# Two-block transformer kernel: tensor_tensor adds rewritten, the w_out load moved to another queue, and the output products of tiles 2 and 3 regrouped

## What was changed

Three things change. (1) VectorE's four adds for each of the chunks 12 to 23 of `ada` are written as `scalar_tensor_tensor` (times 1.0, then add; the diff shows the first). (2) The two DMAs of `w_out` (4 MB) leave SP's queue, where they stood ahead of `keysT` and of biases 4 to 7, and are issued by ScalarE in step 37 of the attention. (3) In the 28 steps the output products of tiles 2 and 3 stand one behind the other on TensorE in four separate banks; the queries of unit 1 come behind them at steps 17 and 18; VectorE adds tile 2 to `x` at steps 14 and 17 and tile 3 at step 27, behind the first indices; gathers 0 to 3 no longer wait for `h2` of all tiles, gather 4 does.

```diff
 def unit_steps(first, later):
-    return {**{first: 0}, **{LEAD + PERIOD * (u - 1) + later: u for u in range(1, 16)}}
+    return {first: 0, first + 16: 1, **{LEAD + PERIOD * (u - 1) + later: u for u in range(2, 16)}}
...
-QUERY_AT = {1: (0, range(0, 4)), 2: (0, range(4, 8)),
-            **{LEAD + PERIOD * (u - 1) + step: (u, (k,)) for u in range(1, 16) for k, step in enumerate((2, 3, 4, 6, 7, 8, 10, 11))}}
+QUERY_AT = {1: (0, range(0, 4)), 2: (0, range(4, 8)), 17: (1, range(0, 4)), 18: (1, range(4, 8)),
+            **{LEAD + PERIOD * (u - 1) + step: (u, (k,)) for u in range(2, 16) for k, step in enumerate((2, 3, 4, 6, 7, 8, 10, 11))}}
...
 def out_bank(i, half):
-    return (6 if i < 2 else 0) + (1 - i % 2 + half) % 2
+    return ((7, 6), (6, 7), (2, 3), (0, 1))[i][half]
...
 # SyncE
-            wout_v = a["w_out"].rearrange("(k p) n -> p k n", p=128)
             q.wait_ge(s["p_item"], 22)
-            for half in (0, 1):
-                e.dma_start(w_out[:, :, H[half]], wout_v[:, :, H[half]]).then_inc(s[f"d_wout{half}"], 16)
             for n in range(2):
                 e.dma_start(keysT[n], a["keysT"][:, 1024 * n:1024 * n + 1024]).then_inc(s["d_keys"], 16)
...
 # GpSimd, gathers
                 if n == 0:
                     q.wait_ge(s["p_out"], 8)
+                if n == 4:
                     q.wait_ge(s["v_h2"], 12)
...
 # TensorE
-                for i in (2, 3):
-                    step = t - 6 * (i - 2)
-                    if step == 3:
-                        mix_b(i)
-                    if 5 <= step < 9:
-                        project_out(i, (step - 5) // 2, range(4 * (step % 2 == 0), 4 * (step % 2 == 0) + 4))
+                if t == 3:
+                    mix_b(2)
+                    mix_b(3)
+                if 5 <= t < 13:
+                    project_out(2 + (t - 5) // 4, (t - 5) // 2 % 2, range(4 * (t % 2 == 0), 4 * (t % 2 == 0) + 4))
...
             def weighted_row(n):
+                if n == 0:
+                    q.wait_ge(s["v_x1"], 16)
...
 # ScalarE, attention loop
+                if u == 37:
+                    q.wait_ge(s["p_item"], 22)
+                    q.wait_ge(s["g_wlo"], 9)
+                    for half in (0, 1):
+                        e.dma_start(w_out[:, :, H[half]], ...).then_inc(s[f"d_wout{half}"], 16)
...
 # ScalarE, the 28 steps
-                for i in (2, 3):
-                    step = t - 6 * (i - 2)
-                    if step == 10:
-                        square_x(i)
-                    if step == 11:
-                        root_x(i)
+                if t in (18, 27):
+                    square_x(2 + t // 27)
+                    root_x(2 + t // 27)
...
 # VectorE, ada_adds
-                e.tensor_tensor(w[:, 0:4, :], w[:, 0:4, :], w[:, 4:8, :], ALU.add).then_inc(s["v_ada"], 1)
+                e.scalar_tensor_tensor(w[:, 0:4, :], w[:, 0:4, :], 1.0, w[:, 4:8, :], ALU.mult, ALU.add).then_inc(s["v_ada"], 1)
...
 # VectorE, the 28 steps
-                for i in (2, 3):
-                    step = t - 6 * (i - 2)
-                    if step == 4:
-                        mix_b(i)
-                    if step in (7, 9):
-                        add_out(i, (step - 7) // 2)
-                    if step == 13:
-                        norm2(i)
-                    if step == 14:
-                        shift2(i)
+                if t == 4:
+                    mix_b(2)
+                    mix_b(3)
+                if t in (14, 17):
+                    add_out(2, t // 17)
+                if t == 21:
+                    norm2(2)
+                    shift2(2)
+                if t == 27:
+                    add_out(3, 0)
+                    add_out(3, 1)
+                    norm2(3)
+                    shift2(3)
```

More of the change, by code:

```diff
@@ L639, in mix_b @@
                     q.wait_ge(s["v_mixA"], 3)
-                elif i == 2:
+                elif i == 1:
+                    q.wait_ge(s["v_x1"], 1)
+                else:
                     q.wait_ge(s["v_o"], 24)
-                else:
-                    q.wait_ge(s["v_x1"], 4 * (i - 1) + 1)
                 turn4(bank[mix_bank(i)], o[1][i], range(4)).then_inc(s["p_mixB"], 1)
@@ L651, in project_out @@
                     q.wait_ge(s["v_mixA"], 4)
[L652 to L655, removed]
+                elif half == 0 and i == 1:
+                    q.wait_ge(s["v_x1"], 3)
+                elif i == 2:
+                    q.wait_ge(s["v_s"], 2 * NU)
                 for k in ks:
@@ L1151, in _ @@
                     root(0, 4)
+                if u == 37:
+                    q.wait_ge(s["p_item"], 22)
+                    q.wait_ge(s["g_wlo"], 9)
+                    for half in (0, 1):
+                        e.dma_start(w_out[:, :, H[half]], a["w_out"].rearrange("(k p) n -> p k n", p=128)[:, :, H[half]]).then_inc(s[f"d_wout{half}"], 16)
                 if 39 <= u < 43:
@@ L1486, in ada_adds @@
                     q.wait_ge(s["g_mul"], (n - 12) // 2 + 1)
-                e.tensor_tensor(w[:, 0:4, :], w[:, 0:4, :], w[:, 4:8, :], ALU.add).then_inc(s["v_ada"], 1)
+                e.scalar_tensor_tensor(w[:, 0:4, :], w[:, 0:4, :], 1.0, w[:, 4:8, :], ALU.mult, ALU.add).then_inc(s["v_ada"], 1)
                 q.wait_ge(s["v_ada"], base + 1)
-                e.tensor_tensor(w[:, 0:2, :], w[:, 0:2, :], w[:, 2:4, :], ALU.add).then_inc(s["v_ada"], 1)
+                e.scalar_tensor_tensor(w[:, 0:2, :], w[:, 0:2, :], 1.0, w[:, 2:4, :], ALU.mult, ALU.add).then_inc(s["v_ada"], 1)
                 q.wait_ge(s["v_ada"], base + 2)
                 q.wait_ge(s["p_ada"], n - 1 if n > 13 else 12)
-                e.tensor_tensor(v, w[:, 0, :], w[:, 1, :], ALU.add).then_inc(s["v_ada"], 1)
+                e.scalar_tensor_tensor(v, w[:, 0, :], 1.0, w[:, 1, :], ALU.mult, ALU.add).then_inc(s["v_ada"], 1)
                 q.wait_ge(s["v_ada"], base + 3)
-                e.tensor_tensor(v[r:r + 1, :], v[r:r + 1, :], brow[p], ALU.add).then_inc(s["v_ada"], 1)
+                e.scalar_tensor_tensor(v[r:r + 1, :], v[r:r + 1, :], 1.0, brow[p], ALU.mult, ALU.add).then_inc(s["v_ada"], 1)
             def ada_columns(n):
```

## The computation

```python
ada = silu(c) @ w_ada + b_ada                       # 6 vectors of 1024: shift, scale, gate, twice
h = rms_norm(x, g1) * (1 + scale1) + shift1
o_a, o_b = windowed_gqa(h @ w_in ...), neighbourhood_attention(...)
mixed = concat(rms_norm(o_a), rms_norm(o_b))
x = x + gate1 * (mixed @ w_out)                     # w_out is 1024 x 1024
h2 = rms_norm(x, g2) * (1 + scale2) + shift2
# PEER: queries, two top-16 lists a head, top 16 of their 256 sums: 128 experts a token
idx = choose(h2 @ w_query, sub_keys)
z = einsum('td,thkd->thk', h2, u_experts[idx])
x = x + gate2 * einsum('thk,thkd->td', gelu(z) * softmax(scores), v_experts[idx])
```

## Where the time went without the edit

| | us |
|---|---|
| time, median of 3 runs | 2375.43 (2372.8 to 2375.44) |
| the profiled execution's time; its span | 2379.11; 2377.1 |
| first and last start of a gather of `ring` | 400.2; 1713.8 |
| DMA engines busy in 400 to 1716 | 1.01 of the stretch, 414 GB/s |
| VectorE add of halves (L1487), 128x1024, undisturbed; scalar_tensor_tensor of the same size (L1646) | 1.22; 1.28 |
| VectorE busy in the adds of chunks 12 to 23, 12 of each: L1487, L1489, L1492, L1494 | 17.9, 12.6, 16.9, 14.8 |
| four k of an output product on TensorE (L658, 8 passes) | 3.60 |
| multiply and add of one half to `x` on VectorE (L1636, L1638) | 0.69 each |
| `norm2` and `shift2` of a tile on VectorE (L1646, L1651) | 1.28 and 1.22 |
| sorting on VectorE from L1738 to the first indices (L1766) | 392.89 to 399.94 |
| queries of unit 1 ready, ScalarE's copy (L1182); exponentials of the first gates (L1198) | 388.46; 394.55 |
| first dot product (L1840) | 406.05 |

### Profiler output for the unedited kernel

The page is one execution under the profiler, slowest core; times in us unless marked ns, Lnnn a source line. Parts: engine busy times, 40 slices in busy tenths (PEclk is TensorE's granted clock), DMA queues, the critical chain, the costliest instruction groups (busy, mean ns, idle before and its releaser), DMA issues. The chain is left out here.

```text
span 2377.1 us, 21680 instructions
## 1 busy us (share of the span) xinstructions
PE 2104.4 (89%) x6824; PEld 1156.8 (49%) x6824; DVE 1363.3 (57%) x3021; ACT 918.7 (39%) x2349; POOL 917.2 (39%) x543
## 2 busy tenths in 40 slices
PE   5789896998888999887799999999878998999999
PEld 4578553333333333333233333333335555788887
DVE  5853335777778777776654454444466553432432
ACT  2434431444445444445333344333324452331321
POOL 1432001566655576663466775677610000000000
PEclk9899798999999999999899999999987998999999
DMA  9530422999999999999999999999911002223231
GB/s 364 189 113 19 169 115 107 422 421 412 417 405 403 414 421 421 412 416 394 421 420 408 420 422 401 414 423 421 411 64 66 1 1 71 89 89 106 89 107 53
DMA packets 117443, 649.56 MB, mean 273 GB/s; under 512 B 10808, under 2 KB 29136, under 8 KB 45520
## 3 DMA queue, kind: packets, MB, share of 16 engines
q0 software_dynamic: 73728, 536.90, 54.8%
q1 hardware_dynamic: 42736, 110.14, 12.7%
q10 hardware_dynamic: 864, 1.13, 0.1%
HBM read 646.03 MB, written 2.10 MB: 273 GB/s over the span
## 5 line engine op out<-in xcount | busy, mean ns | idle before, releaser
L776 PE MATMUL bank<-ring,diag 128*128 128x512 f32 x2048 | 994.9, 613 | 157.4 <-ACT diag L1271 154.8
L475 POOL DMA_INDIRECT ring<-in_uv,idx x512 | 830.1, 1621 | 658.6 <-PE bank L776 218.5
L1840 DVE CUSTOM_DVE_ANT_0 zjunk<-ring,h 128x1024 bf16<-128x1024 f32 x512 | 627.2, 1225 | 454.7 <-DMA ring<-in_uv,idx 454.5
L776 PEld LDWEIGHTS bank<-ring,diag 128*128 128x128 f32 x2048 | 368.2, 191 | 720.9 <-ACT diag L1271 436.7
L1265 ACT ACTIVATE zg<-z 128x1 f32<-128x1 f32 x512 | 103.5, 202 | 704.0 <-DVE z L1840 703.6
L1271 ACT ACTIVATE diag<-ident,weight 128x128 f32<-128x128 f32 x512 | 205.5, 401 | 16.7
L743 PE MATMUL bank<-w_inb,hTb 128*128 128x512 f32 (+1 forms) x320 | 145.3, 556 | 0.7 <-ACT hTb L1259 0.7
L2051 DVE TENSOR_TENSOR ml_lo<-mlp_raw,ml_hi 128x2048 fp32r<-128x2048 f32 x32 | 73.4, 2293 | 114.4 <-ACT ml_hi L1409 114.4
L710 PE MATMUL bank<-w_q,h2T 128*128 128x512 f32 x256 | 131.3, 602 | 3.6 <-ACT h2T L1177 3.6
L1409 ACT ACTIVATE ml_hi<-mlp_raw 128x2048 fp32r<-128x2048 f32 x32 | 61.1, 1908 | 121.8 <-PE bank L507 107.6
L505 PE MATMUL bank<-hTm_hi,ml_hi 128*128 128x512 f32 x256 | 100.9, 394 | 1.6 <-DVE hTm_lo L2046 1.6
(11 more groups left out here) (249 smaller groups left out, 2614.1 us busy)
## 6 DMA issues: line engine op xcount, KB each, us to landing
ada_w<-in_w_ada SPq DMA_DIRECT2D x24, 1024.0 KB
mlp_raw<-in_w_up SPq DMA_DIRECT2D x16, 1024.0 KB, 5.5
mlp_raw<-in_w_down SPq DMA_DIRECT2D x16, 1024.0 KB, 5.0
win_raw<-in_w_in SPq DMA_DIRECT2D x9, 1024.0 KB, 7.6
w_inb<-in_w_in SPq DMA_DIRECT2D x8, 1152.0 KB, 26.3
w_q<-in_w_query SPq DMA_DIRECT2D x8, 1024.0 KB, 8.5
ring<-in_uv,idx POOLq DMA_INDIRECT x512
bias_b<-in_bias_b SPq DMA_DIRECT2D x16, 256.0 KB, 3.8
```

The costliest lines, as they stand in the source:

```text
L475: e.indirect_dma_start(ring[n % RING], None, a["uv"], bass.IndirectOffsetOnAxis(ap=idx[i][:, j:j + 1], axis=0)).then_inc(s[f"d_ring{n % RI ...
L776: t = e.matmul(bank[2 * (i % 2) + half], diag[n % 4], ring[n % RING][:, 1024 + 512 * half:1536 + 512 * half], start=(j == 0), stop=(j == 127))
L1840: e.tensor_tensor_reduce(out=zjunk, in0=ring[n % RING][:, 0:1024], in1=h2[:, i, :], scale=1.0, scalar=0.0, op0=ALU.mult, op1=ALU.add, accu ...
```

## Measured

The edit saved 0.53% of the run time.

| | before | after |
|---|---|---|
| median of 6 runs, us | 2374.11 (2368.5 to 2376.22) | 2360.7 (2357.2 to 2363.4) |
| ratio | | 0.9947, 95% interval 0.993 to 0.9963 |
| span of the profiled execution | 2377.1 | 2355.5 |
| first gather; last gather | 400.2; 1713.8 | 373.5; 1697.8 |
| first dot product | 406.05 | 393.59 |

The median fell by 13.4 us, 0.5%; by the ratio and its interval the gain is 12.6 us, between 8.8 and 16.6. The two spans differ by 21.6 us, but single executions scatter: behind the last gather, where the change alters nothing, the two traces still differ by some 5.5 us (2377.1 - 1713.8 = 663.3 against 2355.5 - 1697.8 = 657.7). There the same instructions ran at a granted clock of 0.83 and 0.89 before, 0.85 and 0.92 after, in the two stretches of attention of the second block. So the trace is used here for what happens up to the gathers, and the medians for the gain.

The account below looks back on a forecast made before the run. From 400 us on the gathers keep the DMA engines busy, so only their start and refill count. From 2375.4 us, adds +1.5, load -6 and first sorting -8 were summed to 2362 us, range 2350 to 2370.

Parts of the forecast that it names:

- The gathers fill the DMA engines: From 400 us on gathers keep the DMA engines busy; the change acts only through when they start and refill.
- The adds would stay blocked: VectorE's adds beside GpSimd: both forms read two SBUF tensors, so no relief; a scalar_tensor_tensor had stretched to 2.76 us.
- The adds would cost 1.5 us on the path: VectorE's 48 adds: new form about 0.06 us more each, 2.9 us, of which perhaps 1.5 on the path.
- The load would give 6 us: VectorE's 12.84 us idle until bias 4: bias alone costs about 7, ScalarE pays about 1 for issues; gain 6.
- The microsecond that ScalarE's two issues were to cost: ScalarE, issuing the moved w_out load, was to pay about 1 us.
- The first sorting would give 8 us through gather 4, not 19 through gather 0: Start of gathers: indices at 381 instead of 400, but gather 4 waits for tile 3's h2, so gain 8 us.
- The forecast first indices, 381 us: First sorting without tile 3's adds, norm and product waits: first indices at 381 us on the old clock instead of 400.
- The 403 us forecast for it: Gather 4, behind exponentials near 394, adds 397, root 400 and norm: out at 403 us against 405.4 before.
- The strongest way to be slower: ScalarE: tile 3's square and root behind unit 1 delay first dot product 15 us, DMAs dry up: 2381; slower 0.05.

## Looking back

### Why the prediction was right, and where it was off

The time forecast was 2362 us and the measured one 2360.7, the forecast gain 13 us and the measured one 13.4. The main causes of the outcome are two, and both act on when the gathers get going: 4 MB of `w_out` no longer stand ahead of the attention's biases (alone 5.2 us, ratio 0.9978), and four rows are fetched while the queries of unit 1 and tile 3 are being finished (the regrouping with them alone 7.6 us, ratio 0.9968; without that head start 9 us of the whole gain are lost). The size fits: between gathers 32 and 511 of the kernel before a row took 2.58 us (1235.6 us for 479), so four rows are an estimated 10 us of the DMA engines' work, done ahead. The forecast sum itself, 2375.4 + 1.5 - 6 - 8, is 2362.9, which was written as 2362. That it came so near the median is in part luck: the load (5.2 for 6) and the regrouping (7.6 for 8) gave 1.2 us less than forecast, and the 1.5 us for the adds, which did not come, made up for it.

*The gathers fill the DMA engines, so a gain must shift their start.* Right. The DMA engines are busy 1.01 of the stretch of the gathers, at 414 GB/s. In the changed kernel gather 8 is 13.8 us earlier than before, gather 32 14.8 us, and the last of 512 is 16.1 us earlier: the lead is neither given back nor multiplied over 1300 us.

*The adds would stay blocked.* Right: rewritten alone they gave 1.0002. The argument was one row of a scalar_tensor_tensor that ended behind GpSimd's end, and it held: of the rewritten adds eight were stretched, as many as before, to between 3.70 and 5.62 us. The Trainium skill, "SBUF — State Buffer", section "Who interferes with whom", has the rule that a VectorE instruction with two SBUF inputs contends with a GpSimd instruction that reads SBUF and that the later one is blocked fully. By that rule the form of the instruction is no way out. This case's traces agree, with 4.66 us in either form for an add of 0.42 that started 0.13 us behind GpSimd's instruction.

*The adds would cost 1.5 us on the path.* This step failed, by its size: VectorE's time in the 48 adds was 62.2 us before and 62.3 after, so nothing is lost. (The times alone can't tell: rewriting only the adds changed them by between -2.8 and +3.8 us.) The 0.06 us for each add came from a scalar_tensor_tensor of 128x1024 that multiplies by a column of the tile (1.28 us). With a constant, the same size takes 1.21 us, no more than the tensor_tensor (1.22), and 128x256 takes 0.42 in both forms, against 0.485 for the same multiply and add with a column (the earlier chunks of `ada`). So the cost was read from a form that was not the one in the change.

*The load would give 6 us: of VectorE's 12.84 us of waiting for bias 4 only 7 are the bias's, the rest would be waited for the scores.* Right, and nearly to the number: with the load moved alone a wait of 5.68 us for TensorE is left, so 7.2 us went, and the start of the gathers moved by 7.8 (7.2 with the scatter of the program's start taken off). The time fell by 5.2 us, with an interval of 1.7 to 8.8. The microsecond that ScalarE's two issues were to cost is not seen: ScalarE issued them at 253.83 and 254.25, beside a root and a load of its table (254.00 to 255.28), and its exponentials started 1.61 us behind that root, as in the kernel before (255.30 - 253.69 and 256.33 - 254.72). With `w_out` left on its queue and put behind the biases the time fell as much (ratio 0.9969). The Trainium skill, "DMA: Bandwidth & Descriptors", section "Queues, rings and completion order", says that each DMA engine consumes a queue's descriptors in ring order; by that, 4 MB ahead in the queue delay the bias. The traces agree: bias 4 was waited for until 268.5 with `w_out` ahead; with `w_out` behind, unit 40 ran at 261.37 and the bias was not waited for.

*The first sorting would give 8 us through gather 4, not 19 through gather 0.* Right. With the regrouping alone the first gather was 19.9 us earlier and the steady rows only 6.7 to 8.0 (gathers 8 to 256); the time fell by 7.6. The forecast first indices, 381 us, came at 380. The step that carried the estimate was that gathers 4 and on wait for `h2` of tile 3, which stands behind the gate exponentials, which stand behind the queries of unit 1. The trace has each link: 11.82 us of VectorE's idle time until the exponentials, tile 3's adds, 2.82 us for its root, then gather 4. The 403 us forecast for it were 400.81. Nearly all of the difference arose up to the exponentials: unit 1's queries ended at 386.3 and not 387.5, and the exponentials came at 391.4 and not 394; the three links behind them were sized at 9 us and took as long (391.4 to 400.5). The gain of 8 was read at the fifth dot product, and there it was 10.2 us (406.96 against 417.17); the rows behind it waited for their DMAs again, and by gather 32 the lead was down to 8.0.

*The strongest way to be slower, a late first dot product with idle DMAs,* did not come: the first dot product was earlier, not later, in every kernel that had the regrouping. A part of its mechanism is there, though. With the early gathers taken away, the changed kernel gained 3.6 us (ratio 0.9985), less than moving the load alone (5.2), and its gathers stood 2.4 us behind it at row 32. So the new order of the products in itself delays the moment at which `h2` of all tiles and the indices are ready (394.0 against 392.2 us), and the head start of four rows more than pays for it. The intervals of the two ratios overlap, so only the trace shows these 2.4 us.

What stays open: the gathers' own pace drifts by up to 3.5 us between traces of the same loop (with the load moved alone 8.2 us ahead of before at row 32, 4.7 at row 511), and it was not looked into. The two profiled executions differ by 5.5 us behind the last gather; the granted clocks there differ too (0.83 and 0.89 against 0.85 and 0.92), but that they are the whole cause is not shown.

### What to carry to other kernels

When a wait that a DMA ended is to be priced, look at when the wait's other operands became ready; of 12.84 us here only the 7.2 behind the scores could be won. A prefetch can start when its addresses exist and its buffers are free; waiting for all that its consumer needs throws away the slots that lie between (here four rows, 9 us). And before a large load is put on another queue, try it behind the small ones on its own queue: here that gave as much (ratio 0.9969) as the second queue (0.9978).

### What was not expected of the hardware

- An add on a single partition (1x256) is blocked as long as one on 128: 3.70 us instead of 0.42 while GpSimd ran its product of 128x2048. As long as GpSimd has a next instruction, each small add pays for a whole one. It goes the other way too: GpSimd's low part of 128x2048 that started at 95.14, while an add of VectorE ran from 95.04 to 96.27, took 5.57 us instead of 4.51.
- scalar_tensor_tensor in fp32 takes the time of tensor_tensor when its scalar is a constant (1.21 and 1.22 us for 128x1024), and 1.28 when the scalar is a column (128x256: 0.42, 0.42 and 0.485).
- Kernels that don't differ up to that point reached their first `ada` add of this kind anywhere from 66.23 to 67.64 us, and the same instructions behind the last gather took 658 and 663 us in the traces of after and before. Single executions of the kernel before took 2366.7 to 2382.9 us, so a change of a few us can't be read from one span.
